# Attention's last product regrouped by head: high and low value columns in one stationary tile, in an eight-core hybrid decoder block

## The chip, the cores and the metric

The kernel runs on the 8 cores of one Trainium2 chip. Every core owns 256 of the 2048 positions and computes all that they need by itself; no core talks to another. The metric is device microseconds of the slowest core, as the median of several executions.

## The reference

One layer with two parallel branches, float32 throughout:

```
u = rms_norm(x, norm_w);  proj = u @ w_in        # 1024 -> 8 x 512 columns
branch 1: HGRN2 gated linear recurrence, 4 heads of 128, RMS-normed, times silu(z)
branch 2: 8 heads of 64, rope on q and k; three causal dilated windows
          (128,1), (512,4), (2048,16), each a softmax, mixed by their log-sums
          o_at = sum_i softmax(lse)_i * softmax_i(q k^T / 8) v;  o_at *= silu(z)
y = concat(o_hg, o_at) @ w_out;  out = rms_norm(x + y, final_norm_w)
```

The mixture of three softmaxes is one softmax in which a key counts as often as windows reach it; the kernel puts the logarithm of that count into an additive mask.

## The kernel before, in words

Each float32 operand that TensorE multiplies at speed is split into a high part (rounded to the type fp32r) and a low part (the rest), and a product is three matmuls: high by high, high by low, low by high. ScalarE writes the high part, VectorE or GpSimd subtracts it for the low part.

All engines walk one hand-written list of steps (`all_steps`, lines 68 to 114); each engine carries out the part of a step that is its own, in that order, so a step's place in the list is its place in every engine's queue. Semaphores alone tie the engines together.

The change lies in the attention stage, the loop `for g in range(GROUPS_AT)` at line 102, with 8 groups. Before, a group is a pair of heads and one of the two query tiles (128 queries each): g = 2 * pair + qt. It has two units (one head, one query tile), u = 2 * g + z. The steps, with the engine parts in their order:

- `SC` (u): TensorE makes the scores of a unit in banks 0 to 2 with six matmuls (`scores`, line 741; widths 512, 512, 64 or 256, each twice), after the VectorE has taken the unit before out of these banks. VectorE adds the mask and writes `pr` in SBUF (`take_scores`, line 1365): 1088 columns for query tile 0, 1280 for query tile 1.
- `EX` (u): ScalarE's exponential in place, with the row sum. `N` (u): VectorE's reciprocal of the sum, then GpSimd's diagonal matrix `rdiag` with it. `NS` (u): TensorE spreads that diagonal over all partitions, into columns 256 to 511 of the accumulator bank (bank 6 or 7, by g).
- `PT` (g, b), b = 0 to 4: TensorE turns 4 blocks of 128 by 128 probabilities (two key tiles, two heads), ScalarE copies them as `pT_hi`, VectorE subtracts for `pT_lo`. Query tile 0 has 9 key tiles, the last of 64 rows only (`NEAR_TILE`), and query tile 1 has 10. So batch 4 holds two 64-row blocks for even g and four full ones for odd g.
- `PV` (g, b): `weigh`, line 780. Per key tile, the stationary operand is the value tile of two heads (128 keys by 2 x 64 columns), first `v_hi` and then `v_lo`; the moving operand is 256 columns: the two heads' turned probabilities of one query tile. Half of the product (one head's values by the other's probabilities) is never read. Three matmuls of 256 columns per key tile: 27 for even g, 30 for odd g, 228 in all.
- `AO` (g): `attended`, line 1387, on VectorE: two operations multiply the gate by the spread sums and, after a wait for both, two multiply it by the accumulator. Each is of 64 partitions by 128 columns. It stands behind `PT` (g+1, 3) and ahead of `PT` (g+1, 4).
- `MA` (pair): ScalarE and GpSimd split the finished gate into `mT_hi`, `mT_lo`. `W` (n, i): a quarter of an output weight group is split, by ScalarE (`w_hi`, line 837) and then GpSimd (`w_lo`, line 1020); one such quarter stands in each group behind `PT` (g, 4).

Within group g the order is: SC of the odd unit of the next group, PT g 2, PV g 0, PT g 3, AO g-1, PV g 1, EX of that unit, PT g 4, W, PV g 2, N, PT g+1 0, SC of the even unit two groups on, PV g 3, MA, PT g+1 1, EX, N, PV g 4, NS, NS. After the last group come AO 7, MA 3, the last two weight groups, and `Y`: the output projection (`out_rows`, line 799, 4 x 48 matmuls of 256 columns), the residual and the final norm.

Helpers hide some lines: VectorE's and GpSimd's two-operand operations are recorded at lines 1088 and 1003 (`tt`), VectorE's operation with a scalar at 1091.

Of the kernel before, what the change touches and what calls it, by code (L numbers as in the profile page):

```python
# [8 lines left out]
F32 = mybir.dt.float32  # L9
F32R = mybir.dt.float32r  # L10
# [4 lines left out]
P = 128  # L15
# [123 lines left out]
def build(nc, x_tok, x_cols, x_res, w_all, norm_w, gate_g, lb_logits, final_w, rope, masks, tri_masks, out):  # L139
    k_dram = nc.dram_tensor("keys", (2, HEADS_AT, 32, 2, KEYS), F32, kind="Internal").ap()  # L140

    with ExitStack() as ctx:
# [92 lines left out]
        pr1, mask1, pr0 = (after_angles.take(name, [WIDTH[i]]) for name, i in (("pr1", 0), ("mask1", 1), ("pr0", 0)))  # L235
# [9 lines left out]
        v_hi = at("v_hi", XH_AT + XN // 2, [2, V_TILES, GC], F32R)  # L245
        v_lo = at("v_lo", XL_AT + XN // 2, [2, V_TILES, GC], F32R)
# [5 lines left out]
        hsq, fw = r3.take("hsq", [GC]), r3.take("fw", [D])  # L252
        hsum = at("hsum", XL_AT + XN // 2, [Q_TILES, D])
# [86 lines left out]
        def value_parts(b):  # L340

            t = 2 * b
            if t == NEAR_TILE:
                return ((slice(0, NEAR), slice(t, t + 1), slice(0, GC)),)
            return ((slice(0, P), slice(t, t + 2), slice(0, 2 * GC)),)
# [4 lines left out]
        def unit(u):  # L350

            return u // 4, (u // 2) % 2, 2 * (u // 4) + u % 2
# [11 lines left out]
        def batch(g, b):  # L364
            return KEY_TILES[g % 2][2 * b:2 * b + 2]

        def batch_shape(g, b):

            return slice(0, rows_of(batch(g, b)[0])), len(batch(g, b))
# [129 lines left out]
        def _(pe):  # L499
# [265 lines left out]
            def turn_probs(g, b):  # L765
# [7 lines left out]
                for i, t in enumerate(batch(g, b)):  # L773
                    for z in range(2):
                        col = (2 * b + i) * P
                        last = nc.tensor.transpose(pT_bank(n)[0:rows_of(t), (2 * i + z) * P:(2 * i + z + 1) * P],  # L776
                                                   pr[(2 * g + z) % 4][:, col:col + rows_of(t)], ident[:, :])
                last.then_inc(S["pt_mm"], 1)

            def weigh(g, b):  # L780
                n = nth("PV", g, b)
                pe.wait_ge(S["pt_read"], n + 1)
                if b == 0:

                    pe.wait_ge(*((S["ao_done"], 2 * (g - 1)) if g >= 2 else (S["mt_done"], 4)))
                pair = g // 2
                cols = slice((pair % 2) * P, (pair % 2) * P + P)
                for i, t in enumerate(batch(g, b)):
                    r_ = slice(0, rows_of(t))
                    vh, vl = (v[r_, pair // 2, t, cols] for v in (v_hi, v_lo))  # L790
                    ph, pl = (x[n % 3][r_, i].rearrange("p a b -> p (a b)") for x in (pT_hi, pT_lo))
                    dst = acc_bank(g)[:, 0:2 * P]
                    first, end = b == 0 and i == 0, b == BATCHES - 1 and i == len(batch(g, b)) - 1
                    nc.tensor.matmul(dst, vh, ph, start=first, stop=False)  # L794
                    nc.tensor.matmul(dst, vh, pl, start=False, stop=False)
                    last = nc.tensor.matmul(dst, vl, ph, start=False, stop=end)  # L796
                last.then_inc(S["pv_mm"], 1)

            def out_rows(cp):
# [6 lines left out]
                if cp == 3:  # L806
                    pe.wait_ge(S["ao_done"], 2 * GROUPS_AT)
# [24 lines left out]
        def _(act):  # L832
# [91 lines left out]
            def values_high(hg, b):  # L924
                act.wait_ge(S["v_mm"], nth("V", hg, b) + 1)
                bank_ = v_bank(VALUED.index(("V", hg, b)))
                for rows, tiles, cols in value_parts(b):
                    last = nc.scalar.copy(v_hi[rows, hg, tiles, :].rearrange("p a b -> p (a b)"), bank_[rows, cols])
# [38 lines left out]
            def probs_high(g, b):  # L967
# [4 lines left out]
                src = pT_bank(n).rearrange("p (i z q) -> p i z q", i=2, z=2)  # L972
                rows, many = batch_shape(g, b)
                nc.scalar.copy(pT_hi[n % 3][rows, 0:many], src[rows, 0:many]).then_inc(S["pt_hi"], 1)  # L974

            def attended_high(pair):
                act.wait_ge(S["ao_done"], 4 * (pair + 1))
# [567 lines left out]
```

## Time and profile before

| | |
|---|---|
| median of 2 runs | 540.75 us (540.67 to 540.83) |
| the profiled execution's own time | 539.04 us |
| its span, first to last instruction, core 5 (the slowest) | 537.3 us |
| spans of the 8 cores | 530.7 to 537.3 us |
| granted TensorE clock, mean, of the 8 cores | 0.981 to 0.989 |
| busy, core 5: TensorE, weight load, VectorE, ScalarE, GpSimd | 500.9, 470.2, 285.8, 196.1, 151.1 us |

The span leaves out 1.7 us of the execution (539.04 less 537.3). A share of busy time is an average over stages with different limits; the rows below are of the attention stage, from some 427 to 508 us, and of two places that show a cost in another stage. TensorE's matmuls (PE) and weight loads (PEld) are two rows of the record: a load overlaps the matmul before it.

### The profile page before, as it was taken

To read this page: it belongs to the slowest core of one execution; us is meant where nothing else is said; L and a number is where in the kernel's file an instruction comes from. 1 tells how busy PE (TensorE), PEld (TensorE's weight loads), DVE (VectorE), ACT (ScalarE), POOL (GpSimd) and SP (SyncE) were. 2 spreads that over 40 slices of the span, in tenths; PEclk is the share of its full clock that TensorE was granted. 3 is DMA by queue.
4 is the path that set the end of the run, shared out by engine and by line. 5 is a ranking of instruction groups with operands and counts; after the bars stand their busy time and mean duration, and the time that the engine had idled before them with its cause. 6 is when DMAs were issued, how large, how long until landed. Compare 5 with 4: busy or idle time off the path is not lost.

```text
span 537.3 us, 8791 instructions; the slowest of 8 cores (530.7 to 537.3 us)
## 1 busy us (share of the span) xinstructions
PE 500.9 (93%) x3596; PEld 470.2 (88%) x3596; DVE 285.8 (53%) x587; ACT 196.1 (36%) x364; POOL 151.1 (28%) x146
## 2 busy tenths in 40 slices
PE   0399899999999999999999999999999989999994
PEld 0389798989999989989999998988999988899894
DVE  0858675711894693410494821486542267787613
ACT  5384636432511221222422210130323267676541
POOL 1664040424900000104613030070332102333371
PEclk9999999999998998999998979999999999999998
DMA  8989090035500000004810140477368991200412
GB/s 225 299 268 296 26 303 1 1 80 131 149 16 1 1 1 1 1 23 95 223 36 1 50 108 1 145 235 184 109 210 228 231 256 50 80 0 11 145 44 78
DMA packets 29847, 58.31 MB, mean 109 GB/s; under 512 B 3184, under 2 KB 10992, under 8 KB 29552
## 3 DMA queue, kind: packets, MB, share of 16 engines
q1 hardware_dynamic: 29808, 57.76, 37.9%
q8 instruction: 28, 0.46, 0.4%
q14 instruction: 11, 0.09, 0.1%
HBM read 47.52 MB, written 6.55 MB: 101 GB/s over the span
## 4 chain that ended last, share of the span: by engine, by line
PE 85%; DMA 4%; DVE 4%; ACT 3%; POOL 1%; issue 1%; SPq 0%; DVEq 0%; POOLq 0%; ACTq 0%
PE bank L511 12%; PE bank L512 11%; PE bank L513 11%; PE bank L565 5%; PE bank L566 5%; PE bank L567 5%; PE bank L527 4%; PE bank L526 4%; PE bank L525 4%; PE bank L756 3%; PE bank L776 3%; PE bank L652 3%; DMA xtok<-in_x_tok 2%; PE bank L794 2%; PE bank L607 2%; PE bank L796 1%
## 5 line engine op out<-in xcount | busy, mean ns | idle before, releaser
L1003 POOL TENSOR_TENSOR w_lo<-w_raw,w_hi 128x512 fp32r<-128x512 f32 x80 | 103.6, 1320 | 161.3 <-ACT w_hi L837 144.3
L837 ACT CAST w_hi<-w_raw 128x512 fp32r<-128x512 f32 x80 | 47.1, 619 | 51.0 <-DMA w_raw<-in_w_all 50.5
L511 PE MATMUL bank<-w_hi,xh 128*128 128x256 f32 x224 | 64.7, 289 | 0.0
L513 PE MATMUL bank<-w_hi,xl 128*128 128x256 f32 x224 | 63.9, 285 | 0.0
L512 PE MATMUL bank<-w_lo,xh 128*128 128x256 f32 x224 | 63.9, 285 | 0.0
L511 PEld LDWEIGHTS bank<-w_hi,xh 128*128 128x128 f32 x224 | 43.6, 195 | 0.2 <-issue 0.2
L512 PEld LDWEIGHTS bank<-w_lo,xh 128*128 128x128 f32 x224 | 43.6, 195 | 0.0
L513 PEld LDWEIGHTS bank<-w_hi,xl 128*128 128x128 f32 x224 | 43.5, 194 | 0.0
L565 PE MATMUL bank<-xh,w_hi 128*128 128x512 f32 x96 | 39.5, 411 | 2.9 <-POOL xl L1003 2.9
L566 PE MATMUL bank<-xl,w_hi 128*128 128x512 f32 x96 | 38.7, 403 | 0.0
L567 PE MATMUL bank<-xh,w_lo 128*128 128x512 f32 x96 | 38.5, 401 | 0.0
L511 PE MATMUL bank<-bh,w_hi 128*128 128x256 f32 (+1 forms) x128 | 37.3, 291 | 1.0 <-DVE td L1088 1.0
L512 PE MATMUL bank<-bl,w_hi 128*128 128x256 f32 (+1 forms) x128 | 37.0, 289 | 0.0
L513 PE MATMUL bank<-bh,w_lo 128*128 128x256 f32 (+1 forms) x128 | 37.0, 289 | 0.0
L511 PE MATMUL bank<-w_hi,bh 128*128 128x256 f32 (+1 forms) x112 | 32.5, 290 | 0.0
L512 PE MATMUL bank<-w_lo,bh 128*128 128x256 f32 (+1 forms) x112 | 32.2, 288 | 0.0
L513 PE MATMUL bank<-w_hi,bl 128*128 128x256 f32 (+1 forms) x112 | 32.2, 287 | 0.0
L1008 POOL TENSOR_SCALAR ms_o<-ms_o 128x2 f32<-128x2 f32 x4 | 1.8, 444 | 106.8 <-ACT staged L921 106.8
L1088 DVE TENSOR_TENSOR pT_lo<-bank,pT_hi 128x512 fp32r<-128x512 f32 (+1 forms) x40 | 26.4, 663 | 8.2 <-ACT pT_hi L974 7.4
L974 ACT CAST pT_hi<-bank 128x512 fp32r<-128x512 f32 (+1 forms) x40 | 22.4, 563 | 22.1 <-PE bank L776 22.1
L1372 DVE CUSTOM_DVE_ANT_0 pr<-bank,mask 128x1088 f32<-128x1088 f32 (+1 forms) x16 | 22.2, 1386 | 9.7 <-PE bank L756 9.7
L794 PE MATMUL bank<-pT_hi,v_hi 128*128 128x256 f32 (+1 forms) x76 | 24.4, 322 | 1.7 <-DVE pT_lo L1088 1.7
(217 smaller groups left out, 1431.7 us busy)
## 6 DMA issues: line engine op xcount, KB each, us to landing
w_raw<-in_w_all SPq DMA_DIRECT2D x80, 256.0 KB, 5.1
xtok<-in_x_tok SPq DMA_DIRECT2D x16, 512.0 KB, 8.9
x_raw<-in_x_cols SPq DMA_DIRECT2D x12, 512.0 KB, 11.1
ks<-keys SPq DMA_DIRECT2D x16, 336.0 KB, 12.3
keys<-turned SPq DMA_DIRECT2D x8, 512.0 KB, 4.6
b_raw<-in_x_cols SPq DMA_DIRECT2D x2, 1024.0 KB, 12.9
qd<-turned SPq DMA_DIRECT2D x16, 128.0 KB, 3.2
tab<-in_rope SPq DMA_DIRECT2D x1, 1344.0 KB, 7.5
```

The source lines that it names most:

```text
L511: nc.tensor.matmul(dst, a_hi, b_hi, start=(k == 0), stop=False)
L512: nc.tensor.matmul(dst, a_hi, b_lo, start=False, stop=False)
L513: last = nc.tensor.matmul(dst, a_lo, b_hi, start=False, stop=(k == KT - 1))
L565: nc.tensor.matmul(out_, a_hi, b_hi, start=(k == 0), stop=False)
L566: nc.tensor.matmul(out_, a_hi, b_lo, start=False, stop=False)
L567: last = nc.tensor.matmul(out_, a_lo, b_hi, start=False, stop=(k == KT - 1))
L794: nc.tensor.matmul(dst, vh, ph, start=first, stop=False)
L837: nc.scalar.copy(w_hi[slot(n)][:, ks_, :], w_raw[slot(n)][:, ks_, :]).then_inc(S["w_hi_done"], 1)
L974: nc.scalar.copy(pT_hi[n % 3][rows, 0:many], src[rows, 0:many]).then_inc(S["pt_hi"], 1)
L1003: return nc.gpsimd.tensor_tensor(dst, a, b, op)
L1088: return nc.vector.tensor_tensor(dst, a, b, op)
L1372: nc.vector.tensor_tensor_reduce(out=pr[u % 4][:, 0:WIDTH[qt]], in0=sc_bank[:, 0:WIDTH[qt]], in1=(mask0, mask1)[qt][:, :], scale=1.0, scal ...
```

## The change

A group becomes one head with both its query tiles: g is the head, and the unit order follows (`unit`). The probabilities' batches are turned for both query tiles at once; batch 4 holds the three blocks that are left (tiles 8 and 9 for query tile 1, the 64-row tile for query tile 0). Values are kept as [tile and head, high or low, 64], so that one stationary tile is a head's 64 high and 64 low value columns. The moving operands are the high and then the low probabilities, so the accumulator's rows 0 to 63 are high values and rows 64 to 127 low values, each times the whole probabilities. Batches 0 to 3 take 4 matmuls of 256 columns each, batch 4 takes 6 of 128 columns (two of them with 64 rows): 22 a group, 176 in all. `attended` multiplies the gate by the spread sums, writes high and low rows times the gate into two new tiles, and adds these: four operations of 64 partitions by 256 columns, with two waits between them. `pr1` is widened to 1280 columns. The list of steps is unchanged.

```diff
         def unit(u):
-            return u // 4, (u // 2) % 2, 2 * (u // 4) + u % 2
+            return u // 4, u % 2, u // 2
+        def batch(b):
+            if b < BATCHES - 1:
+                return [(2 * i + qt, qt, 2 * b + i) for i in range(2) for qt in range(Q_TILES)]
+            return [(0, 1, 8), (1, 1, 9), (2, 0, NEAR_TILE)]
+        def batch_width(b):
+            return len(batch(b)) * P
+        def values_of(h, t):
+            return v_parts[h // 4][0:rows_of(t), 4 * t + h % 4].rearrange("p a d -> p (a d)")
...
             def weigh(g, b):
...
-                    nc.tensor.matmul(dst, vh, ph, start=first, stop=False)
-                    nc.tensor.matmul(dst, vh, pl, start=False, stop=False)
-                    last = nc.tensor.matmul(dst, vl, ph, start=False, stop=end)
+                parts = pT_hi[n % 3], pT_lo[n % 3]
+                if b < BATCHES - 1:
+                    for i in range(2):
+                        for part in parts:
+                            last = nc.tensor.matmul(acc_bank(g)[:, 0:HALF], values_of(g, 2 * b + i), part[:, i].rearrange("p a b -> p (a b)"),
+                                                    start=b == 0 and i == 0 and part is parts[0], stop=False, skip_group_check=True)
+                else:
+                    for place, qt, t in batch(b):
+                        for part in parts:
+                            last = nc.tensor.matmul(acc_bank(g)[:, qt * P:qt * P + P], values_of(g, t),
+                                                    part.rearrange("p i q c -> p (i q c)")[0:rows_of(t), place * P:place * P + P],
+                                                    start=False, stop=part is parts[1] and t != 8, skip_group_check=True)
...
             def probs_high(g, b):
...
-                nc.scalar.copy(pT_hi[n % 3][rows, 0:many], src[rows, 0:many]).then_inc(S["pt_hi"], 1)
+                part = slice(0, batch_width(b))
+                nc.scalar.copy(pT_hi[n % 3].rearrange("p i q c -> p (i q c)")[:, part], pT_bank(n)[:, part]).then_inc(S["pt_hi"], 1)
...
             def attended(g):
-                pair, qt = g // 2, g % 2
+                pair, z = g // 2, g % 2
+                rows = slice(HD * z, HD * z + HD)
+                gate_, sums = gate[pair // 2][rows, pair % 2, :], acc_bank(g)[rows, 2 * P:]
                 dve.wait_ge(S["pv_mm"], BATCHES * (g + 1))
                 dve.wait_ge(S["spread_mm"], 2 * (g + 1))
-                rows = [slice(HD * z, HD * z + HD) for z in range(2)]
-                gates_ = [gate[pair // 2][rows[z], pair % 2, qt * P:qt * P + P] for z in range(2)]
-                for z in range(2):
-                    tick(tt(gates_[z], spread(2 * g + z)[rows[z]], gates_[z]))
+                tick(tt(gate_, sums, gate_))
                 settle()
-                for z in range(2):
-                    tt(gates_[z], acc_bank(g)[rows[z], z * P:z * P + P], gates_[z]).then_inc(S["ao_done"], 1)
+                tick(tt(high_part[rows, :], acc_bank(g)[0:HD, 0:HALF], gate_))
+                tick(tt(low_part[rows, :], acc_bank(g)[HD:P, 0:HALF], gate_))
+                settle()
+                tt(gate_, high_part[rows, :], low_part[rows, :], ALU.add).then_inc(S["ao_done"], 1)
```

The counts of the semaphore `ao_done` are halved wherever they are waited for, `probs_low` follows `probs_high`, the value casts (line 928) and subtractions (line 1309) write the new layout with the same numbers of elements, and `turn_probs` walks `batch(b)`.

## Rows read from the trace of the kernel before

**Rows 1.** The page's first line.
```profile
span 537.3 us, 8791 instructions; the slowest of 8 cores (530.7 to 537.3 us)
```

**Rows 2.** Windows, attention stage: PE, PEld, DVE, ACT, POOL busy, clock, DMA share, GB/s.
```profile
441.00:507.50 66.50, 63.51 (x473) 58.30 (x474) 51.24 (x109) 44.46 (x78) 21.85 (x27) 1.00 0.19 64
```

**Rows 3.** Timeline, weight loads from one odd unit's scores to the next: start, length.
```profile
458.40 1.23 PEld L756 LDWEIGHTS bank<-ks,qd 128*128 128x128 f32 x6
459.58 0.46 PEld L776 LDWEIGHTS bank<-ident,pr 128*128 128x128 f32 x4
...
460.73 0.46 PEld L776 LDWEIGHTS bank<-ident,pr 128*128 128x128 f32 x4
...
463.46 0.42 PEld L776 LDWEIGHTS bank<-ident,pr 128*128 128x128 f32 x4 [0.60 <-ACT pr L965]
...
466.36 0.18 PEld L794 LDWEIGHTS bank<-pT_hi,v_hi 64*128 64x128 f32 x1 [0.17 <-issue]
...
466.58 0.19 PEld L796 LDWEIGHTS bank<-pT_hi,v_lo 64*128 64x128 f32 x1
466.90 0.52 PEld L763 LDWEIGHTS bank<-rdiag,ones 128*128 128x128 f32 x4
467.34 0.76 PEld L756 LDWEIGHTS bank<-ks,qd 128*128 128x128 f32 x4
```

**Rows 4.** Timeline, ScalarE, the same stretch.
```profile
461.47 0.59 ACT L974 CAST pT_hi<-bank 128x512 fp32r<-128x512 f32 x1 [0.57 <-PE bank L776]
461.96 1.37 ACT L965 ACTIVATE pr<-pr,mins 128x1280 f32<-128x1280 f32 x1
```

**Rows 5.** Timeline, VectorE, the same stretch and one later row.
```profile
459.88 1.49 DVE L1372 CUSTOM_DVE_ANT_0 pr<-bank,mask 128x1280 f32<-128x1280 f32 x1 [0.95 <-PE bank L756]
...
461.30 1.49 DVE L1088 TENSOR_TENSOR pT_lo<-bank,pT_hi 128x512 fp32r<-128x512 f32 x2
462.70 1.25 DVE L1088 TENSOR_TENSOR gate<-bank,gate 64x128 f32<-64x128 f32 x4
463.98 0.42 DVE L1088 TENSOR_TENSOR pT_lo<-bank,pT_hi 64x256 fp32r<-64x256 f32 x1
...
480.36 1.24 DVE L1088 TENSOR_TENSOR gate<-bank,gate 64x128 f32<-64x128 f32 x4
```

**Rows 6.** Timeline, weight loads with 256 and with 128 moving columns (L607, L609).
```profile
63.33 0.19 PEld L609 LDWEIGHTS bank<-i_parts,ktok_lo 128*128 128x128 f32 x1
63.46 0.19 PEld L607 LDWEIGHTS bank<-i_parts,ktok_hi 128*128 128x128 f32 x1
63.57 0.19 PEld L609 LDWEIGHTS bank<-i_parts,ktok_lo 128*128 128x128 f32 x1
```

**Rows 7.** Groups by form, 425 to 537 us: busy us, mean ns, idle before.
```profile
L1372 DVE CUSTOM_DVE_ANT_0 pr<-bank,mask 128x1088 f32<-128x1088 f32 x8 | 10.3, 1286 | 4.0 <-PE bank L756 4.0
...
L1377 DVE RECIPROCAL rsum<-lsum 128x1 f32<-128x1 f32 x16 | 2.3, 151 | 0.0
```

**Rows 8.** Timeline, GpSimd's weight split in the stage.
```profile
464.27 1.29 POOL L1003 TENSOR_TENSOR w_lo<-w_raw,w_hi 128x512 fp32r<-128x512 f32 x1 [4.64 <-ACT w_hi L837]
```

**Rows 9.** Timeline, 382 to 386 us: VectorE with both inputs in SBUF beside GpSimd.
```profile
382.81 2.57 POOL L1003 TENSOR_TENSOR w_lo<-w_raw,w_hi 128x512 fp32r<-128x512 f32 x2
...
384.79 1.15 DVE L1088 TENSOR_TENSOR ta<-ta,tc 128x512 f32<-128x512 f32 x1
385.85 0.68 DVE L1088 TENSOR_TENSOR tb<-tb,td 128x512 f32<-128x512 f32 x1
```

**Rows 10.** Timeline, the end of the stage.
```profile
504.63 1.24 DVE L1088 TENSOR_TENSOR gate<-bank,gate 64x128 f32<-64x128 f32 x4
...
505.74 1.27 POOL L1003 TENSOR_TENSOR w_lo<-w_raw,w_hi 128x512 fp32r<-128x512 f32 x1 [3.02 <-ACT w_hi L837]
...
506.65 0.39 PE L794 MATMUL bank<-pT_hi,v_hi 128*128 128x256 f32 x1 [0.70 <-DVE pT_lo L1088]
...
507.83 0.36 PE L818 MATMUL bank<-w_hi,mT_hi 128*128 128x256 f32 x1
```

More of the change, by code:

```diff
@@ L234, in build @@
         after_angles = Room(OHG_AT, r2.at)
-        pr1, mask1, pr0 = (after_angles.take(name, [WIDTH[i]]) for name, i in (("pr1", 0), ("mask1", 1), ("pr0", 0)))
+        pr1, mask1, pr0 = (after_angles.take(name, [WIDTH[i]]) for name, i in (("pr1", 1), ("mask1", 1), ("pr0", 0)))
         ta, tb, tc, td = (r2.take(n, [512]) for n in ("ta", "tb", "tc", "td"))
@@ L244, in build @@
         mask0 = r2.take("mask0", [WIDTH[0]])
-        v_hi = at("v_hi", XH_AT + XN // 2, [2, V_TILES, GC], F32R)
-        v_lo = at("v_lo", XL_AT + XN // 2, [2, V_TILES, GC], F32R)
+        v_parts = [at(f"v_parts{hg}", start + XN // 2, [V_TILES * 4, 2, HD], F32R) for hg, start in enumerate((XH_AT, XL_AT))]
         ks = [at(f"ks{h}", (XH_AT, XL_AT)[h // 4] + (h % 4) * KEYS, [KEYS], F32R) for h in range(HEADS_AT)]
@@ L252, in build @@
         hsq, fw = r3.take("hsq", [GC]), r3.take("fw", [D])
+        high_part, low_part = r3.take("high_part", [HALF]), r3.take("low_part", [HALF])
         hsum = at("hsum", XL_AT + XN // 2, [Q_TILES, D])
@@ L772, in turn_probs @@
                     pe.wait_ge(*v_bank_read(len(VALUED) - 1))
-                for i, t in enumerate(batch(g, b)):
-                    for z in range(2):
-                        col = (2 * b + i) * P
-                        last = nc.tensor.transpose(pT_bank(n)[0:rows_of(t), (2 * i + z) * P:(2 * i + z + 1) * P],
-                                                   pr[(2 * g + z) % 4][:, col:col + rows_of(t)], ident[:, :])
+                for place, qt, t in batch(b):
+                    col = KEY_TILES[qt].index(t) * P
+                    last = nc.tensor.transpose(pT_bank(n)[0:rows_of(t), place * P:place * P + P], pr[(2 * g + qt) % 4][:, col:col + rows_of(t)], ident[:, :])
                 last.then_inc(S["pt_mm"], 1)
@@ L783, in weigh @@
                 if b == 0:
[L785 to L793, printed above, removed]
-                    nc.tensor.matmul(dst, vh, ph, start=first, stop=False)
-                    nc.tensor.matmul(dst, vh, pl, start=False, stop=False)
-                    last = nc.tensor.matmul(dst, vl, ph, start=False, stop=end)
+                    pe.wait_ge(*((S["ao_done"], g - 1) if g >= 2 else (S["mt_done"], 4)))
+                parts = pT_hi[n % 3], pT_lo[n % 3]
[5 more added lines that the diff above has]
+                else:
+                    for place, qt, t in batch(b):
+                        for part in parts:
+                            last = nc.tensor.matmul(acc_bank(g)[:, qt * P:qt * P + P], values_of(g, t),
+                                                    part.rearrange("p i q c -> p (i q c)")[0:rows_of(t), place * P:place * P + P],
+                                                    start=False, stop=part is parts[1] and t != 8, skip_group_check=True)
                 last.then_inc(S["pv_mm"], 1)
@@ L927, in values_high @@
                 for rows, tiles, cols in value_parts(b):
-                    last = nc.scalar.copy(v_hi[rows, hg, tiles, :].rearrange("p a b -> p (a b)"), bank_[rows, cols])
+                    last = nc.scalar.copy(v_parts[hg][rows, tiles, 0, :], bank_[rows, cols].rearrange("p (a d) -> p a d", d=HD))
                 last.then_inc(S["v_hi_done"], 1)
@@ L1308, in values_low @@
                 for rows, tiles, cols in value_parts(b):
-                    last = tt(v_lo[rows, hg, tiles, :].rearrange("p a b -> p (a b)"), v_bank(VALUED.index(("V", hg, b)))[rows, cols],
-                              v_hi[rows, hg, tiles, :].rearrange("p a b -> p (a b)").bitcast(F32), ALU.subtract)
+                    last = tt(v_parts[hg][rows, tiles, 1, :], v_bank(VALUED.index(("V", hg, b)))[rows, cols].rearrange("p (a d) -> p a d", d=HD),
+                              v_parts[hg][rows, tiles, 0, :].bitcast(F32), ALU.subtract)
                 last.then_inc(S["v_read"], 1)
```

22 lines of the change are left out of this document (7 added, 15 removed).

## The prediction

> **What bounds the kernel now.** I read the spans of the cores first (one core's trace speaks for the span of 537.3 us [rows 1]), then busy time by windows over the attention stage. There the reader sees TensorE busy for 63.5 of 66.5 us at a clock of 1.00, that is at the level of 2.4 GHz, and VectorE for 51.2 [rows 2]. That looks like a stage bound by TensorE, and the change takes 52 of its 228 value matmuls away. But a busy TensorE is made of pipelined ends, so I laid the stage out from the timeline, to see which wait ends last.
>
> The stage repeats by pairs of groups: the gate operations start at 462.70 and again, two groups on, at 480.36 [rows 5]: 17.66 us, 8.83 a group. The reader is to follow one circle through three engines, from the first weight load of an odd unit's scores (call it S, 458.40) to the next such load (467.34) [rows 3]:
>
> - S to S+3.07: scores (1.18), PT 2 and PV 0 (1.15 for 4 + 6 matmuls), PT 3, up to the cast of PT 3 at 461.47 [rows 3, 4].
> - The exponential stands behind this cast in ScalarE's queue and starts at 461.96, S+3.56 [rows 4]. PT 0 of the next group waits for it and its sum: it loads at 463.46, S+5.06, after 0.60 us of idle loads released by ScalarE [rows 3].
> - From there TensorE works through its queue without a wait for another engine: PT 0, scores, PV 3, PT 1, PV 4, four loads of NS, 3.88 us in all [rows 3].
>
> So the circle is 8.94 us here, and 17.66 - 8.94 = 8.72 for the other parity. ScalarE's wait is part of it: only the matmuls between these points count.
>
> VectorE has a circle too: odd unit's take to the next odd unit's take. Take 1.42 (459.88 to 461.30), two pT_lo of 0.61 each (the second can start when its cast ends at 462.06 [rows 4], and 462.70 follows), gate operations 1.28 (462.70 to 463.98), pT_lo 4 some 0.5, reciprocal 0.15 [rows 5, 7], pT_lo 0 0.61, the even unit's take 1.29 [rows 7], then the odd unit's scores with the release, 0.05 + 1.48 (458.40 to 459.88) [rows 3, 5]. Sum 8.0 us: 0.8 under the first circle, so VectorE is hidden today, not by much.
>
> **The change part by part.**
>
> *Price of a matmul.* 10 matmuls and transposes take 1.15 us from load to load [rows 3]: 0.115 each, though their moving operands are 128 or 256 columns wide. Two places show that 128 columns are no cheaper: loads in a chain that alternates 256 and 128 columns come 0.13 and 0.11 us apart, 0.24 a pair [rows 6]. The weight load sets the pace. I take 0.117 for all, also for the 48 short ones of batch 4. Per group: 28.5 matmuls become 22, 228 x 0.117 = 26.7 us become 20.6, at first sight 6.1 us less.
>
> *Price of the 64-row matmuls.* At the change from 128 to 64 rows the load stands 0.17 us idle, "issue", at 466.36, and at the change back the loads are 0.32 apart (466.58 to 466.90) instead of 0.12 [rows 3]: 0.37 us a visit. Before, only even groups make this visit; after, every group does (the 64-row tile of query tile 0 is in each batch 4). Four more visits cost 1.5 us. Bounds: 0 if the matmuls behind it hide it, 0.2 more if both short ones pay.
>
> *The first circle after.* PV 0 is 4 matmuls for 6: -0.23. PV 3 likewise: -0.23. PV 4 is 6 for 3 with a visit as before: +0.35. The unit waited for is now always of query tile 1, so the longer exponential (1.37 us [rows 4]), which this circle already has, comes in every group. 8.94 - 0.23 - 0.23 + 0.35 = 8.83 us for every group, against a mean of 8.83. PV 1 and PV 2 lose matmuls too, but they lie where TensorE waits for the exponential: that wait grows. Some transposes in PT 4 go from four to three there as well. The circle does not move; 0.06 less is possible, from the better place of PT 4. Five periods: 0 to -0.3 us.
>
> *The gate operations.* Four of 64 x 128 take 1.28 us; each has about 0.03 us behind it and does not overlap the next. Four of 64 x 256: that width takes 0.42 us [rows 5]. With 0.03 each, 1.80 us, +0.52 a group. From below, if those without a wait overlap by the 0.08 us that pT_lo shows (0.69 long, 0.61 apart): 1.60. From above: the last one adds two SBUF tiles, which no operation of the stage does now, and GpSimd may be at work. Such an operation took 1.15 us beside GpSimd's weight split and 0.68 right after it [rows 9]; it waited for the split to end at 385.38. So its upper bound is a whole split more, 1.29 us [rows 8]. VectorE's circle is 8.0 + 0.52 = 8.5 us: still 0.3 under 8.83, so in the steady part I cost it at nothing, with TensorE's circle as cover.
>
> Does the split meet the addition? In the group shown the split starts 1.57 us after the first gate operation (464.27 less 462.70) [rows 5, 8]. The addition starts 3 x 0.45 = 1.36 after it. The addition is 0.2 us ahead, and its start wins. This is the closest call of the forecast.
>
> The Trainium skill says of this, in "SBUF — State Buffer", section "Who interferes with whom", that a VectorE instruction with two SBUF inputs contends with a GpSimd instruction that reads SBUF and that whoever issues first holds the pair for the whole instruction; the trace agrees, as 1.15 against 0.68 us shows.
>
> *End of the stage.* Here no scores follow and VectorE's queue decides. Gate operations of group 6 at 504.63, then pT_lo 7 4, then the last PV at 506.65 after 0.70 us of waiting, NS, and the output projection at 507.83 [rows 10]. After: the gate operations are 0.52 longer; the addition now falls behind the split, which here starts 1.11 us after the first gate operation (505.74), even earlier after the change as its batch is ready sooner, at about +0.65 to +0.9: wait 0.5. pT_lo is 384 wide for 512: -0.13. The last PV makes the 64-row visit: +0.37. Together +1.3, and 0.1 for AO 5 on the way: +1.4.
>
> *The rest.* Start: group 0's circle is shorter by two PV, -0.2. Unit 1 now needs the mask of query tile 1, and head 1's keys come a unit later; no row of the stage names a transfer as what ended a wait, so 0 (should the mask be late, once some us). Casts of the values keep their sizes and lie under other projections: 0. The very last gate operations feed only the last eighth of the first output group, 42 x 0.117 = 4.9 us behind its first matmul; they start some 0.4 us behind it and take 1.8, and the cast and split after them are half as wide as a weight's, which takes 1.29 [rows 8] for the split: hidden. Behind the stage all moves by the same amount.
>
> **Sum.** -0.2 - 0.0 + 1.4 = +1.2, less 0.06 x 5 halved for the better place of PT 4: +1.1 us. The profiled execution took 539.04 us (537.3 and 1.7 around it), 1.7 us under the median of 540.75; the sum goes onto the median: 541.9 us. The 6.1 us of TensorE work removed turn into waiting for the exponential.
>
> **Rivals.**
>
> 1. *TensorE's circle does shrink.* The row change is hidden or cheap in batch 4, since it lies among short matmuls. Then 8.83 - 0.37 = 8.46, and VectorE's circle of 8.3 to 8.5 takes over: -0.3 to -0.4 over five periods, -1.8, and +1.0 at the end: 539.7; with the lower bound of the gate operations 538.5. For it: each group is then paced by 22 matmuls for 28.5. Against: the 0.17 "issue" row is there at every visit. 0.20.
> 2. *Slower: the addition loses to the weight split.* Place: each group's AO; price 1.29 us of waiting (less the part already gone) on VectorE. It decides as soon as the split starts less than 1.36 us after the first gate operation, where I reckon 1.57. VectorE's circle: 8.5 + 1.2 = 9.7, 0.9 over 8.83; five periods +4.5, the end +1.4: 546.5. For it: after the change PT 4 is smaller and its cast shorter, which brings the split nearer. Against: it starts behind the exponential, which does not move. 0.15.
> 3. *Short matmuls are cheap.* Six short ones at 0.06 us, as between the starts of a 128-column matmul and its successor, if the loads could hide: 0.3 a group off the first circle, VectorE's then at 8.5: -1.5 in all, 540.4. Against: loads 0.11 apart [rows 6]. 0.05. The Trainium skill gives such a rule in "TensorE: Matmul & The Clock Gate", section "Back-to-back issue gap": N / 2.4 + 2.5 ns alone, some 81 ns at N = 128 with loads; the loads here, 0.11 to 0.13 us apart, disagree.
>
> **How the numbers follow.** Forecast 0.60, rivals 0.20, 0.15, 0.05. The range must leave out 0.2 at most: from 538.2 (rival 1 at its lower bound) to 545.6 (the forecast with a dearer addition and part of rival 2). A measurement of this kernel can tell 2% (10.8 us) from no change. Faster by that would need more than all removed matmuls: 0.01. Slower by that needs every addition to wait for two splits: 0.03. Same: 0.96.
>
> **What would show it.** In the profile after: 176 value matmuls with loads 0.115 apart; "issue" before the 64-row load in each of 8 groups; gate groups of four, 1.8 us long; from one group's gate operations to the next 8.7 to 8.9 us; TensorE's idle before PT 0 grown from 0.4 to 0.7 us or more; the addition 0.42 us long but in group 6. Wrong it is if the period falls under 8.6 (rival 1), or if additions last over 1 us in the middle groups (rival 2), or if short matmuls load under 0.1 us apart (rival 3).

## The result, and the profile after

The kernel after takes 542.31 us (median of 24 runs), the kernel before 540.19 us (23 runs beside them): the ratio is 1.0035, 95% interval 1.0023 to 1.0048, so by the ratio 1.9 us slower (well under 2%), where the forecast said 1.1. In three of the 24 runs of after, and in nearly every execution of a_tail, b_pad, the two drop kernels, a_tail_again, b_tail, a_sc2, b_sc2 and of the kernel before beside them, one die (four cores) or both ran slower; the ratio leaves such runs out, and for these kernels the span of the slowest core of an undisturbed die stands in place of a time.

The page's head, after:

```profile
span 541.2 us, 8687 instructions; the slowest of 8 cores (533.4 to 541.2 us)
```

Windows of the slowest core, with the columns of [rows 2]: the same 66.5 us of the attention stage, then three stretches around its end and one that holds the output projection.

```profile
443.20:509.70 66.50, 59.65 (x420) 52.51 (x420) 53.95 (x109) 44.25 (x78) 22.30 (x27) 1.00 0.18 63
508.00:511.00 3.00, 2.14 (x13) 2.01 (x14) 1.04 (x3) 0.00 (x0) 0.00 (x0) 0.88 0.17 22
511.00:514.00 3.00, 3.00 (x17) 3.00 (x16) 1.43 (x4) 1.44 (x4) 0.96 (x2) 0.55 0.80 325
...
510.30:536.00 25.70, 24.18 (x194) 23.98 (x193) 6.32 (x15) 8.44 (x24) 11.50 (x11) 0.93 0.14 49
```

The stage lost 53 matmuls and 3.9 us of busy TensorE, yet is as long as before. One row has no term in the forecast: behind the stage's end the granted clock is 0.55 over 3 us, so mostly at the lower level of 1.2 GHz, with 17 matmuls in 3 us.

Weight loads from one odd unit's scores to the next, the circle of [rows 3]:

```profile
460.35 1.24 PEld L762 LDWEIGHTS bank<-ks,qd 128*128 128x128 f32 x6
...
463.99 0.19 PEld L794 LDWEIGHTS bank<-pT_hi,v_parts 128*128 128x128 f32 x1 [0.30 <-DVE pT_lo L1092]
...
465.18 0.42 PEld L781 LDWEIGHTS bank<-ident,pr 128*128 128x128 f32 x4 [0.65 <-ACT pr L970]
...
467.64 0.19 PEld L799 LDWEIGHTS bank<-pT_hi,v_parts 128*128 128x128 f32 x1
...
467.97 0.19 PEld L799 LDWEIGHTS bank<-pT_lo,v_parts 128*128 128x128 f32 x1
468.24 0.18 PEld L799 LDWEIGHTS bank<-pT_hi,v_parts 64*128 64x128 f32 x1
468.35 0.19 PEld L799 LDWEIGHTS bank<-pT_lo,v_parts 64*128 64x128 f32 x1
468.60 0.52 PEld L769 LDWEIGHTS bank<-rdiag,ones 128*128 128x128 f32 x4
469.04 0.53 PEld L762 LDWEIGHTS bank<-ks,qd 128*128 128x128 f32 x3
```

The circle is 469.04 less 460.35: 8.69 us. PT 0 loads at S+4.83 (5.06 before, so the 0.23 of PV 0 is there), and from PT 0 to the next scores it is 3.86. TensorE waits twice: 0.30 us for pT_lo ahead of PV 2, which is new, and 0.65 for the exponential. In the next group both waits are the same. Before, the wait for the exponential is 0.60 in even groups [rows 3] and 0.21 in odd ones:

```profile
472.19 0.42 PEld L776 LDWEIGHTS bank<-ident,pr 128*128 128x128 f32 x4 [0.21 <-ACT pr L965]
```

So the waiting grew from 0.40 to 0.95 us a group. The group has 0.66 us less of work for TensorE; 0.55 of that became waiting and some 0.12 became time. The visit to 64 rows costs 0.16 us on the way in (467.97 to 468.24, where neighbours are 0.11 apart) and 0.13 on the way out (468.35 to 468.60, instead of 0.12): 0.29.

VectorE, the same stretch and the next two groups, and GpSimd's split:

```profile
464.57 0.43 DVE L1092 TENSOR_TENSOR gate<-bank,gate 64x256 f32<-64x256 f32 x1
465.03 0.42 DVE L1092 TENSOR_TENSOR high_part<-bank,gate 64x256 f32<-64x256 f32 x1
465.48 0.43 DVE L1092 TENSOR_TENSOR low_part<-bank,gate 64x256 f32<-64x256 f32 x1
465.94 0.42 DVE L1092 TENSOR_TENSOR gate<-high_part,low_part 64x256 f32<-64x256 f32 x1
466.40 0.56 DVE L1092 TENSOR_TENSOR pT_lo<-bank,pT_hi 128x384 fp32r<-128x384 f32 x1
...
473.14 0.41 DVE L1092 TENSOR_TENSOR gate<-bank,gate 64x256 f32<-64x256 f32 x1
...
481.93 0.43 DVE L1092 TENSOR_TENSOR gate<-bank,gate 64x256 f32<-64x256 f32 x1
```

```profile
466.10 1.43 POOL L1007 TENSOR_TENSOR w_lo<-w_raw,w_hi 128x512 fp32r<-128x512 f32 x1 [4.73 <-ACT w_hi L842]
...
474.78 1.30 POOL L1007 TENSOR_TENSOR w_lo<-w_raw,w_hi 128x512 fp32r<-128x512 f32 x1 [4.59 <-ACT w_hi L842]
```

Two groups take 481.93 less 464.57, 17.36 us, where before took 17.66 [rows 5]. The addition at 465.94 is ahead of the split at 466.10 by 0.16 us and takes 0.42; it is the split that is longer there (1.43 for 1.30). All eight cores show this in three of the eight groups.

The end of the stage, VectorE, GpSimd and TensorE, where before has [rows 10]:

```profile
506.01 0.41 DVE L1092 TENSOR_TENSOR gate<-bank,gate 64x256 f32<-64x256 f32 x1
...
507.36 0.85 DVE L1092 TENSOR_TENSOR gate<-high_part,low_part 64x256 f32<-64x256 f32 x1
508.24 0.56 DVE L1092 TENSOR_TENSOR pT_lo<-bank,pT_hi 128x384 fp32r<-128x384 f32 x1
```

```profile
506.67 1.26 POOL L1007 TENSOR_TENSOR w_lo<-w_raw,w_hi 128x512 fp32r<-128x512 f32 x1 [2.59 <-ACT w_hi L842]
```

```profile
508.86 0.33 PE L799 MATMUL bank<-pT_hi,v_parts 128*128 128x128 f32 x1 [1.98 <-DVE pT_lo L1092]
...
510.28 0.56 PE L823 MATMUL bank<-w_hi,mT_hi 128*128 128x256 f32 x1
510.64 0.41 PE L824 MATMUL bank<-w_lo,mT_hi 128*128 128x256 f32 x1
510.85 0.41 PE L825 MATMUL bank<-w_hi,mT_lo 128*128 128x256 f32 x1
```

Here the split starts first and the addition takes 0.85 us, 0.43 of it waiting; PV 7 4 stands idle for 1.98 us (0.70 before), and from 510.28 on the matmuls are 0.21 us apart instead of 0.117.

For all kernels of this study I read the same marks in the traces of all eight cores: from the first scores to the first gate operations (AO 0); the period, AO 0 to AO 5 divided by five; from AO 5 to the first matmul of the output projection; from the first scores to there; and the output projection itself, first to last matmul. In us, the value that most cores share:

| kernel | to AO 0 | period | AO 5 to output | scores to output | output projection |
|---|---|---|---|---|---|
| before | 26.41 | 8.82 | 9.81 | 80.30 | 22.37 to 22.58 |
| after | 26.05 | 8.70 | 11.00 | 80.55 | 23.92 |
| b_drop12 | 26.40 | 8.82 | 9.81 | 80.30 | 22.37 to 22.58 |
| b_drop034 | 25.83 | 8.29 | 8.95 | 76.25 | 22.37 |
| b_pad | 26.42 | 8.82 | 11.24 to 12.22 | 81.75 to 82.74 | 22.37 to 25.35 |
| b_tail | 26.41 | 8.82 | 9.08 | 79.58 | 22.37 to 22.58 |
| a_tail | 26.06 | 8.70 | 8.86 | 78.41 | 22.37 |
| a_short | 26.06 | 8.70 | 9.00 | 78.56 | 22.37 |
| a_full | 25.77 | 8.46 | 10.42 | 78.50 | 23.92 |
| a_sc2 | 24.90 | 7.99 | 8.86 | 73.69 | 22.37 |
| b_sc2 | 25.26 | 8.43 | 9.08 | 76.52 | 22.37 |
| a_new | 26.40 | 7.42 | 7.03 | 70.53 | 22.39 to 22.60 |
| b_new | 27.90 | 8.10 | 7.03 | 75.41 | 22.28 |

So after is 0.36 us ahead at AO 0, gains 0.12 in each of five periods, gives back 1.19 at the stage's end (+0.24 in all), and then takes 1.5 us longer in the output projection. Cores whose clock falls early in the stage (core 7 of after; one of a_tail, one of a_short, three of b_drop12, two of a_full) are 1.6 us later from AO 0 on; kernels of either layout have this, so it is not counted. In cores 0 and 1 of b_pad the granted clock is 0.81 from some 4 to 6 us behind the projection's first matmul on; its two longest output projections, 25.35 and 24.98 us, are theirs, so these two do not show what the wait costs.

### The profile page after: what moved, and what is told of

The parts are those of the page before. It is cut to its first block, busy times and chain, and to the rows that moved or that the text cites. A ratio compares the mean times of both kernels' runs of the same rounds, so it can differ in the third digit from the quotient of the medians.

```text
span 541.2 us, 8687 instructions; the slowest of 8 cores (533.4 to 541.2 us)
## 1 busy us (share of the span) xinstructions
PE 501.3 (93%) x3544; PEld 467.5 (86%) x3544; DVE 286.7 (53%) x587; ACT 196.2 (36%) x364; POOL 151.6 (28%) x146
## 4 chain that ended last, share of the span: by engine, by line
PE 79%; DMA 7%; DVE 5%; ACT 5%; POOL 2%; issue 1%; SPq 0%; DVEq 0%; POOLq 0%; ACTq 0%
PE bank L517 11%; PE bank L519 11%; PE bank L518 11%; PE bank L571 5%; PE bank L572 5%; PE bank L573 5%; DMA w_raw<-in_w_all 4%; PE bank L762 3%; PE bank L658 3%; PE bank L781 2%; PE bank L531 2%; PE bank L533 2%; PE bank L532 2%; DMA xtok<-in_x_tok 2%; ACT pr L970 2%; PE bank L613 1%
## 5 line engine op out<-in xcount | busy, mean ns | idle before, releaser
L781 PE MATMUL bank<-ident,pr 128*128 128x128 f32 (+1 forms) x152 | 23.5, 276 | 4.0 <-ACT pr L970 3.1
```

The lines of the kernel that those rows point to most:

```text
L781: last = nc.tensor.transpose(pT_bank(n)[0:rows_of(t), place * P:place * P + P], pr[(2 * g + qt) % 4][:, col:col + rows_of(t)], ident[:, :])
```

## The experiments

**Where does a removed matmul count?** The product of low values by high probabilities is left out of the kernel before in two places: b_drop12, shown here, leaves it out in batches 1 and 2; b_drop034 has `(0, 3, 4)` in place of `(1, 2)`.

```diff
                     nc.tensor.matmul(dst, vh, ph, start=first, stop=False)
-                    nc.tensor.matmul(dst, vh, pl, start=False, stop=False)
-                    last = nc.tensor.matmul(dst, vl, ph, start=False, stop=end)
+                    if b in (1, 2):
+                        last = nc.tensor.matmul(dst, vh, pl, start=False, stop=end)
+                    else:
+                        nc.tensor.matmul(dst, vh, pl, start=False, stop=False)
+                        last = nc.tensor.matmul(dst, vl, ph, start=False, stop=end)
```

> The kernel before without the product of low values by high probabilities in batches 1 and 2 (left out: 4 of its 27 to 30 value matmuls a group, so some of the output's low part). Theory (the period is a circle through TensorE and the exponential; PV 1 and PV 2 lie where TensorE waits for the exponential): the period from one group's gate operations to the next stays at 8.82 us (0.05 less at most), and TensorE's idle time before PT 0 grows by 0.46 us a group. Rival (TensorE's amount of work sets the period): 4 matmuls of 0.117 us less, period 8.35 us, 2.3 us less over the five periods.

> The kernel before without the product of low values by high probabilities in batches 0, 3 and 4 (left out: 5 or 6 of its 27 to 30 value matmuls a group). Theory (PV 0, PV 3 and PV 4 lie on the circle from the last exponential to the next one's scores): the period falls from 8.82 to about 8.3 us, the output projection starts some 4 us earlier, ratio 0.992 to 0.994. It says also that the change gains at the same places (PV 0, PV 3) and loses only by its batch 4 of six matmuls. Rival 1 (VectorE's circle lies nearer than reckoned, at 8.6 or more): period 8.6 to 8.7, ratio 0.997. Rival 2 (TensorE's amount of work sets it all, b_drop12 falls too): period 8.2.

b_drop12: period 8.82, as before to 0.01 us. Its weight loads show where the four matmuls went (core 5; the rows of PV 2 and of PT 0 in an even group):

```profile
462.50 0.19 PEld L794 LDWEIGHTS bank<-pT_hi,v_hi 128*128 128x128 f32 x1 [0.18 <-DVE pT_lo L1091]
...
463.92 0.42 PEld L776 LDWEIGHTS bank<-ident,pr 128*128 128x128 f32 x4 [0.89 <-ACT pr L968]
```

0.18 us of new waiting ahead of PV 2 and 0.29 more ahead of PT 0 than the 0.60 of [rows 3]: 0.47, the whole of 4 x 0.117. In the odd group PT 0 waits 0.69 for 0.21. The slowest core of an undisturbed die took 536.9 and 538.6 us in its two runs, for 537.8 before. b_drop034: period 8.29, output projection 4.05 us earlier. Here are the gate operations two groups apart, 16.58 us for 17.66:

```profile
461.57 1.24 DVE L1091 TENSOR_TENSOR gate<-bank,gate 64x128 f32<-64x128 f32 x4
...
478.15 1.24 DVE L1091 TENSOR_TENSOR gate<-bank,gate 64x128 f32<-64x128 f32 x4
```

The slowest core of an undisturbed die took 533.5 us (median of 4 runs) for 537.8 before, a ratio of 0.992. The circle through TensorE and the exponential sets the period, and the place of a matmul decides what it is worth. The 5.5 matmuls left out in a group are 0.64 us, and 0.53 of them came. The rest went where VectorE's circle begins to count: in every second group the odd unit's scores stand some 0.2 us later behind the spreads, right at the end of VectorE's take of the unit before (core 2, 455.94 + 1.48 = 457.42):

```profile
455.94 1.48 DVE L1375 CUSTOM_DVE_ANT_0 pr<-bank,mask 128x1280 f32<-128x1280 f32 x1
457.48 0.73 PE L756 MATMUL bank<-ks,qd 128*128 128x512 f32 x2
```

**Does VectorE's longer queue hold the steady part? What does the 64-row visit cost?** a_short drops the low rows and the addition from the gate operations; a_full replaces the 64-row matmuls.

```diff
-                tick(tt(high_part[rows, :], acc_bank(g)[0:HD, 0:HALF], gate_))
-                tick(tt(low_part[rows, :], acc_bank(g)[HD:P, 0:HALF], gate_))
-                settle()
-                tt(gate_, high_part[rows, :], low_part[rows, :], ALU.add).then_inc(S["ao_done"], 1)
+                tt(gate_, acc_bank(g)[0:HD, 0:HALF], gate_).then_inc(S["ao_done"], 1)
```

```diff
+        def weighed(b):
+            return batch(b) if b < BATCHES - 1 else [(0, 1, 8), (1, 1, 9), (1, 0, 9)]
...
-                    for place, qt, t in batch(b):
+                    for place, qt, t in weighed(b):
```

> The kernel after with the product of low values left out of the gate: two gate operations a group (spread sums, high rows) instead of four, so without low_part, high_part and the addition, 0.93 us less of VectorE in each group (left out of the output: the low value part). Theory (VectorE's circle is hidden under the one of TensorE and the exponential in the steady part; only at the end of the stage VectorE's queue counts): period 8.70 us as in after (0.05 at most), from the gate operations of group 5 to the output projection 9.2 to 9.4 us instead of 11.0, and no fall of the granted clock behind it: output projection 22.4 us. Rival (the longer gate operations hold the steady period): period 8.4 us or less.

> The kernel after without the 64-row matmuls: in batch 4 the values of tile 9 stand in for the 64-row tile for query tile 0 (that tile's share of the output is left out and replaced by another). The number and width of the matmuls are the same. Theory (the visit costs TensorE 0.28 us a group, on the circle): period 8.44 to 8.50 us instead of 8.70 (a little less than the whole 0.28, if VectorE's circle of some 8.4 us takes over), at the stage's end 0.3 us less. Rival (the change of rows is hidden behind the matmuls): period 8.70. With the visit gone, what is left of the circle against before is the gain of PV 0 and PV 3, less three short matmuls more in PV 4.

a_short (core 3), gate operations two groups apart, 17.36 us as in after:

```profile
462.25 0.88 DVE L1092 TENSOR_TENSOR gate<-bank,gate 64x256 f32<-64x256 f32 x2
...
479.61 0.88 DVE L1092 TENSOR_TENSOR gate<-bank,gate 64x256 f32<-64x256 f32 x2
```

0.93 us less of VectorE in each group changes the period by nothing (8.70), and the stage's end by 2.0 us (11.00 to 9.00, a little more than expected); no core's clock falls behind the stage. Its two runs took 537.2 and 539.1 us. a_full (core 4), 16.91 us:

```profile
463.76 0.43 DVE L1095 TENSOR_TENSOR gate<-bank,gate 64x256 f32<-64x256 f32 x1
...
480.67 0.43 DVE L1095 TENSOR_TENSOR gate<-bank,gate 64x256 f32<-64x256 f32 x1
```

The visit is worth 0.24 us of the period (8.46 for 8.70), most of the 0.29 that the loads show, and 0.58 at the end, which was expected at 0.3: two visits lie in that stretch. The clock still falls behind the wait (1.96 us) in seven of eight cores, and its one undisturbed run took 540.7 us.

**The end of the stage and the clock.** a_tail moves the gate operations of group 6 behind PT 7 4 (b_tail does the same to before); b_pad puts four copies of 128 by 256 on VectorE at that place in before.

```diff
-        s += [("PV", g, 1)] + ([("EX", a + 1)] if more else []) + [("PT", g, 4), ("W", 16 + g // 4, g % 4), ("PV", g, 2)]
+        s += [("PV", g, 1)] + ([("EX", a + 1)] if more else []) + [("PT", g, 4)] + ([] if more else [("AO", g - 1)]) + [("W", 16 + g // 4, g % 4), ("PV", g, 2)]
```

```diff
+        spare = r3.take("spare", [4, HALF])
...
+                if g == GROUPS_AT - 2:
+                    for i in range(4):
+                        nc.vector.tensor_copy(spare[:, i, :], acc_bank(g)[:, 0:HALF])
```

> The kernel after, with one step of the list moved in the last group only: the gate operations of group 6 stand behind PT 7 4 instead of ahead of it (nothing is left out). Theory (two causes at the stage's end: VectorE's longer gate operations delay pT_lo 7 4, and TensorE's wait of 2.0 us for it is followed by 3.4 us at half the granted clock): TensorE no longer waits 2 us ahead of PV 7 4, from the gate operations of group 5 to the first matmul of the output projection 8.6 to 9.0 us instead of 11.0, no fall of the granted clock near 510 us, so the output projection back from 23.9 to 22.4 us; in all 3.5 us less than after: ratio to before about 0.997. The steady period stays at 8.70 us. Rival A (the fall of the clock comes from the emptier steady part, not from this wait): the wait goes, the clock still falls behind it: 2.0 us less than after, ratio 1.000. Rival B (the wait only moves, to AO 7 or the weights behind it): the output projection starts as late as in after, ratio 1.003.

> The kernel before, with four more VectorE copies of 128 by 256 (some 1.4 us) behind the gate operations of group 6 alone; nothing is left out. Theory (the fall of the clock follows a TensorE wait of about 2 us at this place, whatever the change did elsewhere): TensorE's wait ahead of PV 7 4 grows from 0.7 to about 2.0 us, the output projection starts 1.3 us later, and in most cores the granted clock falls to half right behind it for some 3 us, so that the output projection itself takes 23.9 instead of 22.4 us: 2.8 us slower than before in all. Rival A (the fall comes from the emptier TensorE in the steady part): wait as above, no fall: 1.3 us slower. Rival B (VectorE isn't what PV 7 4 waits for): no change in the start of the output projection.

> The same kernel as a_tail (after, with the gate operations of group 6 behind PT 7 4; nothing left out), for its time. The traces of a_tail gave 2.1 us less to the output projection and 1.5 us less within it than after has. Theory: ratio to before 0.996 to 0.998 (after 1.0035, less 3.6 of 540 us). Rival (the time goes elsewhere, behind the stage): ratio 1.002 or more.

> The kernel before with the same single move (gate operations of group 6 behind PT 7 4; nothing left out). Theory (the stage's end is paced by VectorE's queue in both kernels, and the move takes the gate operations out from ahead of pT_lo 7 4): TensorE's wait ahead of PV 7 4 of 0.7 us goes, from the gate operations of group 5 to the output projection 0.7 to 1.0 us less than 9.81; ratio 0.998 to 0.999. So the kernel after with this move stays 1 us or a little more under it: that is what the regrouping itself is worth in this list (start 0.36, five periods 0.6). Rival (the regrouping is worth nothing without its tail): both ratios equal, within 0.0005.

a_tail (core 2), TensorE at the end, and the window of the output projection:

```profile
504.88 0.32 PE L799 MATMUL bank<-pT_hi,v_parts 128*128 128x128 f32 x1
...
506.30 0.36 PE L823 MATMUL bank<-w_hi,mT_hi 128*128 128x256 f32 x1
506.50 0.28 PE L824 MATMUL bank<-w_lo,mT_hi 128*128 128x256 f32 x1
506.61 0.28 PE L825 MATMUL bank<-w_hi,mT_lo 128*128 128x256 f32 x1
```

```profile
506.30:532.00 25.70, 22.64 (x195) 22.44 (x193) 6.85 (x18) 8.66 (x25) 12.27 (x13) 0.99 0.17 62
```

The wait ahead of PV 7 4 is gone, the output projection follows AO 5 by 8.86 us, and some 195 matmuls take 22.64 us of busy time where after needed 24.18. The undisturbed die's slowest core took 534.7 us (6 runs) and again 535.65 (8 runs) for 537.8: ratios 0.994, under the 0.997 expected, and 0.996, inside 0.996 to 0.998; b_tail 536.7 (7 runs): 0.998, as expected. By the traces the regrouping is then worth 1.17 us in this list (78.41 for 79.58).

b_pad (core 3), VectorE, TensorE and the window:

```profile
504.52 1.25 DVE L1089 TENSOR_TENSOR gate<-bank,gate 64x128 f32<-64x128 f32 x4
505.80 1.42 DVE L1401 COPY spare<-bank 128x256 f32<-128x256 f32 x4
507.23 0.69 DVE L1089 TENSOR_TENSOR pT_lo<-bank,pT_hi 128x512 fp32r<-128x512 f32 x1
```

```profile
507.98 0.56 PE L795 MATMUL bank<-pT_hi,v_hi 128*128 128x256 f32 x1 [2.14 <-DVE pT_lo L1089]
508.34 0.41 PE L796 MATMUL bank<-pT_lo,v_hi 128*128 128x256 f32 x1
```

```profile
508.00:511.00 3.00, 3.00 (x14) 3.00 (x15) 0.40 (x2) 0.00 (x0) 0.00 (x0) 0.50 0.23 33
```

The kernel before, with nothing but this wait made longer, shows the fall too: in six of its eight cores the clock is at half around the output projection's first matmul, in core 3 already in PV 7 4. The output projection starts 1.43 us later where the fall comes behind it, up to 2.44 where PV 7 4 and the spreads are in it. In time it is 540.2 us (3 runs) for 537.8 before, +2.4 where 2.8 was expected. Over all kernels: with the wait ahead of PV 7 4 at 1.96 to 2.14 us (after, b_pad, a_full) the clock falls within some 3 us in 20 of 24 cores; with it at 0.94 us or less (before, both drops, a_tail, b_tail, a_short) in none of 48, nor in the 40 cores of a_tail_again and the four kernels below, where it is 0.13 or less. No run has a wait between 0.94 and 1.96. That the steady part of after is emptier plays no part: a_tail and a_short are as empty. Which of the cores escape was not found.

**Is the removed work worth more in another list?** a_sc2 and b_sc2 move the even unit's scores directly behind PT g 4 (with a_tail's move); a_new and b_new have lists written anew, each for its kernel.

```diff
+        s += [("PV", g, 1)] + ([("EX", a + 1)] if more else []) + [("PT", g, 4)] + ([("SC", a + 2)] if soon else [])
+        s += ([] if more else [("AO", g - 1)]) + [("W", 16 + g // 4, g % 4), ("PV", g, 2)]
...
-        s += ([("PT", g + 1, 0)] if more else []) + ([("SC", a + 2)] if soon else []) + [("PV", g, 3)]
+        s += ([("PT", g + 1, 0)] if more else []) + [("PV", g, 3)]
```

For a_new (the order of b_new stands in its expectation):

```diff
+        s += ([("SC", a + 1)] if more else []) + [("PT", g, 2)] + [("PV", g, 0)] + [("PT", g, 3)] + [("PV", g, 1)] + [("PT", g, 4)]
+        s += ([("EX", a + 1)] if more else []) + [("NS", 2 * g)] + ([("SC", a + 2)] if soon else []) + ([("AO", g - 1)] if g else []) + [("NS", 2 * g + 1)] + [("PV", g, 2)]
+        s += ([("N", a)] if more else []) + [("PV", g, 3)] + ([("PT", g + 1, 0)] if more else []) + ([("PT", g + 1, 1)] if more else []) + [("PV", g, 4)] + ([("EX", a + 2)] if soon else [])
+        s += ([("N", a + 1)] if more else []) + [("W", 16 + g // 4, g % 4)] + ([("MA", g // 2 - 1)] if g and g % 2 == 0 else [])
...
-                nc.tensor.matmul(spread(u), ones[:, :], rdiag[:, u % 4, :], start=True, stop=True).then_inc(S["spread_mm"], 1)
+                nc.tensor.matmul(spread(u), ones[:, :], rdiag[:, u % 4, :], start=False, stop=True, skip_group_check=True).then_inc(S["spread_mm"], 1)
```

> The kernel after with two moves alone: the even unit's scores (two groups on) stand directly behind PT g 4 instead of behind PT g+1 0, and AO 6 behind PT 7 4 (nothing left out). Theory (the earliest the scores' banks are free is when VectorE has taken the odd unit; scores issued there bring the exponential, and so PT 0, forward; this one move gives most of what the whole new list gives): period 7.8 to 7.9 us, first scores to output projection 73 to 74 us (after 80.5, a_new 70.5). Rival (the new list's other moves, PV 2 and PV 3 ahead of PT 0 or the spreads, carry it): period 8.4 or more.

> The kernel before with the same two moves (nothing left out). Theory: period 8.4 us (TensorE now has 28.5 value matmuls a group to fit in, 6.5 of 0.117 more than after), first scores to output projection 76 to 77 us, so some 3.5 us later than a_sc2. Rival (the removed matmuls pay nowhere): the same as a_sc2, within 0.5 us.

> The kernel after with the step list of the attention stage written anew and nothing left out. Within group g the order becomes: SC of the odd unit, PT g 2, PV g 0, PT g 3, PV g 1, PT g 4, EX, first NS, SC of the even unit two groups on, AO g-1, second NS, PV g 2, N, PV g 3, PT g+1 0, PT g+1 1, PV g 4, EX, N, W, MA (the two spreads of the sums no longer clear the bank, since they now stand inside the accumulation, behind PV g 0). Theory (in both lists the stage is held by a circle through TensorE and the exponential, in which the removed matmuls of PV 1 and PV 2 don't lie; once the scores come earlier the amount of TensorE work and VectorE's queue set the pace): period 7.4 to 7.9 us instead of 8.70, from the first scores to the output projection 70 to 73 us instead of 80.5, ratio to before 0.980 to 0.987. Rival (TensorE is as full as it can be at 8.7 us a group, or VectorE's longer gate operations hold it there): period 8.5 or more, ratio above 0.997.

> The kernel before with its own re-written step list, nothing left out: SC of the odd unit, PT g 2, PV g 0, PT g 3, EX, PV g 1, first NS, PT g 4, SC of the even unit two groups on, AO g-1, PV g 2, PV g 3, W, PT g+1 0, MA, second NS, PT g+1 1, N, N, EX, PV g 4. It tells how much of the gain of the re-written list belongs to the list and how much to the change. Theory (with the circle loosened the 6 to 7 matmuls more that a group of before has must be paid, at 0.117 us each): period some 8.05 us instead of 8.82, first scores to output projection 74 to 76 us, 3.5 to 5 us later than the kernel after with its list; ratio 0.989 to 0.993. Rival (the matmuls removed pay nowhere, all gain is the list's): the same time as the kernel after with its new list, within 1 us.

a_new: 530.64 us, ratio 0.981 (0.9779 to 0.984). b_new: 534.54 us, ratio 0.9895 (0.9866 to 0.9924). Windows inside the stage, a_new and then b_new (core 5 of each):

```profile
441.00:491.00 50.00, 49.86 (x373) 46.63 (x372) 46.76 (x95) 39.38 (x69) 17.41 (x22) 1.00 0.19 64
```

```profile
441.00:497.00 56.00, 55.28 (x421) 51.98 (x420) 45.41 (x95) 41.74 (x73) 17.50 (x22) 1.00 0.21 67
```

TensorE stands still for 0.14 of 50 us in a_new, and from 450 to 466 us none of its weight loads waits for another engine; VectorE is busy for 46.8. The amount of TensorE work is the bound now, and VectorE's is close behind. The last of the five periods is shorter in both new lists, since no scores follow in it; over the first four a_new has 7.69 us and b_new 8.42. The 0.73 between them is near what the 6.5 matmuls a group cost, 0.76, less the half visit more that a_new makes, 0.15; what makes up the remaining 0.12 was not looked for. The single move of a_sc2 gives 6.9 of the 10.0 us between after and a_new, 2.1 of them at the stage's end; its period of 7.99 is a little over the expected 7.9. b_sc2 is 2.8 us later than a_sc2, not 3.5.

Between the layouts, first scores to output projection: 1.17 us with the old list mended at its end, 2.83 with the scores moved, 4.88 with each kernel's own list. The same 52 matmuls less, three prices. In the last of the three the lists differ: 1.5 of the 4.88 us lie ahead of AO 0 (27.90 for 26.40), and the groups of b_new alternate between 8.02 and 8.82 us. Whether a better list for the kernel before would narrow it is open; 2.83 is the largest gain in a list that both share.

## Why the prediction was right in sign and near in size

- *The circle*: right that it sets the period and that PV 1 and PV 2 pay nothing (b_drop12). Of its two halves, S to PT 0 came as forecast (4.83). In the other, "PV 4 is 6 for 3 with a visit as before: +0.35" was mis-sized: from the start of PV 4 to the spreads it is 0.96 us (467.64 to 468.60 in the load rows), where before has 0.71 (the 0.17 of "issue" and 466.36 to 466.90), so +0.25: short loads are 0.11 apart and the change to 64 rows costs 0.16. The other half is 3.86, not 4.00; the period fell by 0.12 instead of 0 to 0.06. The idle time forecast to grow from 0.4 to 0.7 us or more ahead of PT 0 is 0.65 there and 0.30 ahead of PV 2.
- *The 64-row visit*: 0.37 forecast, 0.29 by the loads, 0.24 by a_full. The "issue" row forecast ahead of the 64-row load is not there: the loads stand idle for only 0.08 us (467.97 + 0.19 to 468.24), where before they did for 0.17. So rival 1 was partly true: dear as forecast it was not, but its 8.46 needs the visit gone.
- *VectorE hidden in the steady part*: right (a_short: 0.00). Its 1.80 us for four operations measured 1.83.
- *The addition against the split*: forecast 0.2 us ahead, measured 0.16; seven additions of 0.42 and one of 0.85, by the group of after (columns as in [rows 7]) below. Rival 2 did not come about, by that margin. In group 6 the split had started 0.69 us earlier, and the addition waited; in three groups of each core the addition had started some 0.15 us earlier, and the split took 1.43 us. Where the split starts 0.29 us behind, it takes 1.30. The Trainium skill says in "SBUF — State Buffer", section "Who interferes with whom", that issue order decides which of the two blocks; the trace agrees in both directions, though the 0.13 us that the split loses are half of the 0.27 that the addition still had to run.
- *The end*: +1.4 forecast, +1.19 measured. The port wait was 0.43 for 0.5; the end's visit and short loads cost 0.24 for 0.37; AO 5 to AO 6 grew by 0.12.
- *Start*: -0.2 forecast, -0.36 measured.
- *Rival 3*: short matmuls load 0.11 us apart, no cheaper.
- *What failed*: "Behind the stage all moves by the same amount." The output projection took 1.5 us more, in seven of eight cores, because the wait at the stage's end grew from 0.70 to 1.98 us and the granted clock fell to half behind it (a_tail, b_pad). From rows: at half the clock matmuls are 0.213 us apart instead of 0.117, so each loses 0.096, and 1.5 us are 16 of them.

So the sum of +1.1 met +1.9 with two errors against each other: without the clock the stage would have come out at +0.2, 0.9 under the forecast; the clock added 1.5. That the number was near is in part luck.

```profile
L1092 DVE TENSOR_TENSOR gate<-high_part,low_part 64x256 f32<-64x256 f32 x8 | 3.8, 475 | 0.3
```

## What to carry to other kernels

Before counting removed work as time, find the circle that sets the period and ask which of the instructions stand on it; leaving out half of them at one place, and then at the other, tells it in two runs. A change of an engine's amount of work is worth measuring again with a step list made for it: here the same change cost 1.9 us in one list, gained 2.8 in another that both kernels share, and 4.9 where each had its own. And where a change lengthens a wait of TensorE at a stage's end, look at the granted clock behind it: the wait was 1.3 us longer, and what followed cost another 1.5.

## What the runs showed of the hardware

- The clock of a nearly full TensorE (busy 59.65 of 66.5 us in the stage of after, and with the steady part of the kernel before in b_pad) fell from 2.4 to 1.2 GHz behind a single wait of some 2 us, in 20 of 24 cores; waits of 0.94 us or less were not followed by it at this place.
- At the lower level matmuls of 256 columns are 0.213 us from start to start instead of 0.117. Those of 128 columns are no cheaper there: in core 1 of after the fall comes ahead of PV 7 4, and they stand 0.21 to 0.22 us apart, instead of 0.11:

```profile
505.01 0.42 PE L799 MATMUL bank<-pT_hi,v_parts 128*128 128x128 f32 x1
505.23 0.41 PE L799 MATMUL bank<-pT_lo,v_parts 128*128 128x128 f32 x1
```

- The Trainium skill, "TensorE: Matmul & The Clock Gate", section "Part 1: The HAM clock gate (the "warmup" mystery)", has these two levels as half and all of the pulses, given by how busy TensorE has been; the trace agrees as to the two levels. The traces also hold stretches at 0.81, in the disturbed dies and in cores 0 and 1 of b_pad.
- GpSimd's split loses time to VectorE's addition as well (1.43 us for 1.30 where it starts 0.16 us behind it, in three groups of each core), for which the forecast had no term and which stayed hidden.
